# Decay matrices of a chunked delta rule built from running sums spread by DMA instead of TensorE products, in a one-layer hybrid decoder step

## The chip, the cores and the metric

One core of one Trainium2 chip runs the whole step. The metric is the device time of one execution in microseconds; the time of a kernel is the median over its runs. PE is TensorE's matmul, PEld its weight load, DVE VectorE, ACT ScalarE, POOL GpSimd, SP SyncE, which issues every DMA of this kernel from one in-order queue.

## What is computed

One layer over 512 prompt tokens behind 16 meta tokens, and over 8 sampled sequences of one token each. RMSNorm, one wide input projection, two mixers (gated DeltaNet in chunks, and stick-breaking attention, for the samples over 2048 cached keys each), gates, output projection, SwiGLU, final RMSNorm. The change touches the DeltaNet mixer, whose core for one chunk is:

```python
G = jnp.cumsum(g, axis=-1)
decay = jnp.exp(jnp.where(incl, G[..., :, None] - G[..., None, :], -jnp.inf))
a_mat = jnp.where(strict, beta[..., :, None] * jnp.einsum('bhid,bhjd->bhij', k, k) * decay, 0.0)
lmat = a_mat + jnp.eye(c, dtype=F32)
sol = lax.linalg.triangular_solve(lmat, rhs, left_side=True, lower=True, unit_diagonal=True)
qk = jnp.einsum('bhid,bhjd->bhij', q, k) * decay
```

and the last norm, `rmsnorm(hp[:, N_META:], norm_final)`. All arithmetic is float32. The kernel works on chunks of 128 tokens (four, and a fifth of 16), with 8 heads.

## The kernel before, in words

The order of the work is written out by hand for each engine, and semaphores tie the engines together. Projections run as tiles of 128 output columns (`tile_split`, L1090): a weight tile comes in by DMA (`w_load`, four slots), ScalarE rounds it (`split_hi`, L604), VectorE takes the rest (`split_lo`, L612), and TensorE multiplies the three products of the high and low parts (48 matmuls a tile at L1104). ScalarE or VectorE reads the tile out of PSUM, and only then may the next tile but one use those banks. SP issues the weights, the pages of the key and value caches (512 KB each), and all stores.

In order of time:

- 0 to 195 us: norm, queries, keys, values. `decays` (L1321) makes the running sums of the log decays per token and head by matmul, `exp_decays` (L1950) their exponentials.
- 195 to 306 us: attention over the prompt (`attend`), while VectorE multiplies cached keys of the samples (`k_page`, L2278). Behind it SP stores three buffers to DRAM in a row: the attention's output (`obdram`, L969) and the two parts of the normalised input (`nhdram`, `nldram`, L972 and L973), and then issues the next weight tile.
- 306 to 494 us: 24 tiles of the DeltaNet's key, query and value columns, with the short convolution on VectorE (L2359). In tiles 2 to 5 stand the strict decay matrices DR, one for each chunk: GpSimd masks the log decays (`decay_rows`, L2914), TensorE sums them over the chunk (`decay_blocks`, L1257, two matmuls of 512 columns each), ScalarE exponentiates (L1881, two instructions a chunk), GpSimd masks the result (`decay_mask`, L2842). After tile 13 follow the products of the keys (`products`, L1285), VectorE's multiplication by the decay (L2384) and its elimination of 32x32 blocks (L2397, L2400), whose result goes through DRAM into the buffers T and U (`put_inverse`, `get_inverse`, L878).
- 494 to 672 us: the chunk stage. For each chunk TensorE widens the inverse from blocks of 32 to 128 (`level_first`, L1413, and `level_second`, L1426 and L1430, with a copy by ScalarE between, L1972), makes the new values (L1459), the state's update (L1468), the chunk's own outputs (`own_products`, L1480) and, before the next chunk, the inclusive decay matrix DC (`decay_columns`: GpSimd L2914, TensorE L1378, ScalarE L1984, GpSimd L2842). GpSimd also squares the outputs for the norm (L3020). Between these, TensorE multiplies pages of cached values (`v_quad`, four pages each, L1138), and VectorE pages of keys of the last but one sample. SP issues a page when VectorE has released the slot three pages before, a quad when TensorE has used the quad before the last, and waits for the first item in its queue that isn't ready.
- 672 to 1307 us: z and gates, the rest of the samples' attention, merge, output projection, first half of the FFN.
- 1307 to 1453 us: eight tiles of the FFN's second half (22 blocks each). ScalarE squares each finished tile (`square`, L1743), TensorE sums the squares over the partitions by five small matmuls a tile into separate columns (`token_square_sum`, L1087), and at the end VectorE adds those columns (L2829). A transpose per tile (`to_tokens`, L1162) starts the final layout.

## Time and profile before

| what | value |
|---|---|
| median of 3 runs | 1462.84 us (1455.57 to 1469.28) |
| the profiled execution | 1455.1 us, span 1453.4 us |
| busy share of the span | PE 93%, PEld 85%, DVE 55%, ACT 35%, POOL 14% |
| DMA | 261.36 MB, 180 GB/s on average |
| mean granted TensorE clock | 0.971 of full speed |
| chain that ended last | PE 72%, issue 7%, DVE 7%, DMA 4%, ACT 4%, SP's queue 3% |

A matmul counts as busy from its start to its modelled end, and neighbours overlap, so a busy TensorE isn't one at its peak. An engine's idle time matters only where the chain that ended last runs through it, so each stage is read by itself.

### The profile page before, as it was taken

The page shows a single profiled execution, that of the slowest core. Times are in us where ns is not written, and L with a number is a line of the kernel's source. Part 1 is how long each engine was busy: PE and PEld are TensorE (multiplying, and loading weights), DVE is VectorE, ACT ScalarE, POOL GpSimd, SP SyncE. Part 2 cuts the span into 40 slices and gives each one's busy share as a digit, 9 for nine tenths or more (in the row PEclk, how much of TensorE's full clock was granted, in tenths as well). Part 3 has the DMA queues.
Part 4 walks back from the last instruction along what each step waited for, and adds up shares of the span by engine and source line. Part 5 has one row for each costly group of instructions (what it writes and reads, how often), then busy time and mean ns, then how long its engine had stood idle before and what let it go on. Part 6 is the DMA issues. An engine that isn't in the chain of part 4 may idle for free.

```text
span 1453.4 us, 28098 instructions
## 1 busy us (share of the span) xinstructions
PE 1357.6 (93%) x10686; PEld 1239.5 (85%) x10686; DVE 806.5 (55%) x2972; ACT 513.9 (35%) x782; POOL 203.7 (14%) x288
## 2 busy tenths in 40 slices
PE   6997979888999989978998899999999999999998
PEld 5997966677989878767886688898999999999998
DVE  5688739848988768675554422344544343432222
ACT  4323445627854322223223342223332223222112
POOL 1000002213320444301330000000211111100000
PEclk9999989999999999987999999999999999999999
DMA  8569845565533388879579898442333323323231
GB/s 309 148 237 299 293 158 194 174 231 167 159 109 95 105 289 294 313 263 293 185 224 324 307 311 292 131 146 70 92 88 96 94 87 100 90 85 94 80 93 72
DMA packets 255083, 261.36 MB, mean 180 GB/s; under 512 B 22529, under 2 KB 215179, under 8 KB 254405
## 3 DMA queue, kind: packets, MB, share of 16 engines
q1 hardware_dynamic: 254949, 259.57, 55.5%
q8 instruction: 85, 1.39, 0.4%
q14 instruction: 49, 0.40, 0.1%
HBM read 240.05 MB, written 19.68 MB: 179 GB/s over the span
## 4 chain that ended last, share of the span: by engine, by line
PE 72%; issue 7%; DVE 7%; DMA 4%; ACT 4%; SPq 3%; POOL 2%; POOLq 0%; ACTq 0%; DVEq 0%
PE ps L1104 58%; PE ps L1138 3%; DMA wring<-in_w_in 2%; DVE kring L2278 1%; POOL R L2842 1%; SPq L752 1%; PE ps L1585 1%; DMA wring<-in_cache_k 1%; DVE wring L2278 1%; PE ps L1413 1%; SPq L878 1%; SPq L816 1%; DMA xn<-in_cache_v 1%; PE ps L1426 1%; PE ps L1207 1%
## 5 line engine op out<-in xcount | busy, mean ns | idle before, releaser
L1104 PE MATMUL ps<-obT_split,wring_split 128*128 128x268 f32 (+2 forms) x1296 | 263.6, 285 | 0.0
L1104 PE MATMUL ps<-obT_split,qv_split 128*128 128x260 f32 (+2 forms) x1040 | 217.7, 291 | 8.2 <-DVE wring_split L616 6.1
L1104 PEld LDWEIGHTS ps<-obT_split,wring_split 128*128 128x128 f32 (+1 forms) x1296 | 201.1, 188 | 0.5
L616 DVE TENSOR_TENSOR wring_split<-wring,vring_split 128x1024 fp32r<-128x1024 f32 (+1 forms) x92 | 118.5, 1288 | 143.9 <-ACT vring_split L610 143.9
L1104 PE MATMUL ps<-obT_split,vring_split 128*128 128x260 f32 (+1 forms) x960 | 197.3, 287 | 0.8 <-issue 0.8
L1104 PE MATMUL ps<-xn_split,vring_split 128*128 128x260 f32 (+1 forms) x960 | 193.5, 283 | 0.0
L1104 PE MATMUL ps<-xn_split,qv_split 128*128 128x260 f32 (+2 forms) x912 | 186.2, 286 | 0.0
L1104 PEld LDWEIGHTS ps<-obT_split,qv_split 128*128 128x128 f32 (+1 forms) x1040 | 161.1, 189 | 28.8 <-issue 21.4
L616 DVE TENSOR_TENSOR wring_split<-wring,qv_split 128x1024 fp32r<-128x1024 f32 (+1 forms) x73 | 93.0, 1274 | 141.0 <-ACT qv_split L610 140.9
L1104 PEld LDWEIGHTS ps<-obT_split,vring_split 128*128 128x128 f32 x960 | 148.2, 188 | 3.6 <-issue 3.1
L1104 PEld LDWEIGHTS ps<-xn_split,vring_split 128*128 128x128 f32 x960 | 148.2, 188 | 0.1
L1104 PEld LDWEIGHTS ps<-xn_split,qv_split 128*128 128x128 f32 (+1 forms) x912 | 141.4, 188 | 0.4
L1104 PE MATMUL ps<-xn_split,wring_split 128*128 128x260 f32 x704 | 141.0, 282 | 0.0
L610 ACT ACTIVATE vring_split<-wring 128x1024 fp32r<-128x1024 f32 (+1 forms) x92 | 95.0, 1034 | 125.6 <-DMA wring<-in_w_ffn_out 89.3
L1770 ACT ACTIVATE R<-ps 128x536 f32<-128x536 f32 (+1 forms) x64 | 39.1, 611 | 216.6 <-PE ps L1104 216.6
L2278 DVE CUSTOM_DVE_ANT_0 kring<-kring,qv 128x128 f32<-128x128 f32 x480 | 111.5, 300 | 2.2 <-DMA kring<-in_cache_k 2.1
L1104 PE MATMUL ps<-R_split,vring_split 128*128 128x260 f32 x592 | 111.2, 285 | 0.7 <-DVE R L2811 0.7
L1104 PEld LDWEIGHTS ps<-xn_split,wring_split 128*128 128x128 f32 x704 | 108.6, 189 | 0.0
L610 ACT ACTIVATE qv_split<-wring 128x1024 fp32r<-128x1024 f32 (+1 forms) x73 | 76.1, 1044 | 60.3 <-DMA wring<-in_w_in 31.1
L1104 PE MATMUL ps<-R_split,wring_split 128*128 128x260 f32 x464 | 93.2, 282 | 0.0
L1104 PEld LDWEIGHTS ps<-R_split,vring_split 128*128 128x128 f32 x592 | 88.3, 190 | 0.9 <-DVE R L2811 0.9
L2278 DVE DVE_READ_ACCUMULATOR2_ANT dz<- 128x1 f32 x896 | 71.6, 80 | 0.0
(411 smaller groups left out, 2178.3 us busy)
## 6 DMA issues: line engine op xcount, KB each, us to landing
wring<-in_w_in SPq DMA_DIRECT2D x72, 512.0 KB, 5.5
kring<-in_cache_k SPq DMA_DIRECT2D x64, 512.0 KB, 5.3
wring<-in_w_ffn_in SPq DMA_DIRECT2D x44, 512.0 KB, 3.8
vring<-in_cache_v SPq DMA_DIRECT2D x40, 512.0 KB, 5.4
kring<-in_cache_v SPq DMA_DIRECT2D x40, 512.0 KB, 5.8
vring<-in_cache_k SPq DMA_DIRECT2D x24, 512.0 KB, 5.3
R<-in_cache_k SPq DMA_DIRECT2D x24, 512.0 KB, 7.0
obT<-in_cache_v SPq DMA_DIRECT2D x24, 512.0 KB, 5.5
```

The lines of the kernel that those rows point to most:

```text
L610: nc.scalar.activation(fr(w_part(w_high(p), p)), w_part(wring[:, p % RING, :], p), ACT.Copy).then_inc(w_hi, 1)
L616: nc.vector.tensor_tensor(fr(w_part(wlo[:, p % RING, :], p)), w_part(wring[:, p % RING, :], p), w_part(w_high(p), p), ALU.subtract).then_i ...
L752: return sp.value_load(ptab[0:1, b * PAGES + p:b * PAGES + p + 1], min_val=0, max_val=NPHYS - 1)
L816: sp.dma_start(ring[:, i:i + 1, :], io["cache_v"][bass.ds(row, 1), :, :].rearrange("a p n -> p a n"))\
L878: sp.dma_start(buf[o:o + 32, :, o:o + 32], xdram[i][r:r + 8, :].rearrange("h (i j) -> i h j", j=32)).then_inc(inv_state_in[c], 16)
L1104: last = mm(ps[0:m, 2 * (t % 2) + i, 0:n], fr(w), fr(x[k][:, a + i * n:a + i * n + n]), start=(k == 0 and w is w_h and x is hi), stop=(k = ...
L1138: m = mm(ps[32 * i:32 * i + 32, 6 + half, :], dw[:, b, 32 * g:32 * g + 32], ring[:, i, 512 * half:512 * half + 512], start=(g == 0), stop= ...
L1207: m = mm(ps[:, 3 + bank, col + q - a:col + b - a], lhs[:, :], sps[:, h % 2, f:f + b - q], start=(j == 0), stop=(j == len(parts) - 1))
L1413: m = mm(place(c, ("q1", s), h, P), Lm[s][:, h, :], U[:, h, :], start=True, stop=True)
L1426: m = mm(place(c, ("up", s), h, w), T[:, h, :], odd(QL[:, h:h + 1, :], s)[:, 0], start=True, stop=True)
L1770: go(halves(dst[:, first_token(t):TOKENS]), pair(t, m), func).then_inc(act_read, 1)
L2278: m = v.tensor_tensor_reduce(kh, kh, qh, 1.0, 0.0, ALU.mult, ALU.add, dz[:, b % 4, p * H + h:p * H + h + 1])
```

## The change

1. **The decay matrices lose their matmuls.** ScalarE copies the running sums G (and their negatives) out of PSUM; TensorE transposes them once (`cumulative_rows`), ScalarE writes them to a small buffer, and SP stores it to DRAM (`gdram`, one row of 8 heads times 128 tokens for each chunk). For each matrix SP then loads that row into all 128 partitions (`decay_rows`, 512 KB written; 8 KB for the last chunk). GpSimd puts plus or minus 1e30 where the mask is zero, and ScalarE exponentiates in place, one instruction a head, with the token's own sum as bias. Gone are `decay_rows` on GpSimd, `decay_blocks` and `decay_columns` on TensorE. ScalarE's exponentials of DR stand one tile later.
2. **The two stores of the normalised input** are cut into four and issued during attention.
3. **level_first** multiplies only the 64 odd columns a head; ScalarE copies 256 columns a group in place of 512, and the even half of its buffer is zeroed once.
4. **The outputs' squares** move from GpSimd to ScalarE.
5. **The last norm's sum of squares**: GpSimd adds the squares of tiles 0 to 6, and TensorE sums over the partitions twice (the sum, and tile 7), where it did so eight times.

```diff
+            def decay_rows(c, dst):
+
+                n = chunk(c)
+                return sp.dma_start(dst[0:n, :, 0:n], gdram[c:c + 1, :].rearrange("a (h j) -> a h j", h=H)[:, :, 0:n]
+                                    .to_broadcast([n, H, n]))
+
+            def decay_columns(c):
+
+                if c == 0:
+                    sp.wait_ge(k_used, K_CHUNKS)
+                elif c == 1:
+                    sp.wait_ge(g_pool, POOL_AT[0, ("L", 64), 1])
+                else:
+                    sp.wait_ge(g_pe, PE_AT[c - 2, "o2", 1])
+                decay_rows(c, DC[c % 2]).then_inc(dc_in[c % 2], 16)
...
+                        sp.wait_ge(ab_a, 13)
+                        sp.dma_start(gdram.rearrange("c (h j) -> (c h) j", h=H), gT).then_inc(rows_out, 16)
+                    if s == 2 and j in (1, 2):
+                        if j == 1:
+                            sp.wait_ge(rows_out, 32)
+                        for c in ((0, 1), (2, 3, 4))[j - 1]:
+                            decay_rows(c, DR[c]).then_inc(row_in, 16)
...
+                        if i in (3, 6):
+                            k = 4 * (i == 6)
+                            sp.dma_start(nhdram[:, k:k + 4, :], obT2[:, k:k + 4, :]).then_inc(ob_out, 16)
+                        if i in (9, 12):
+                            k = 4 * (i == 12)
+                            sp.dma_start(nldram[:, k:k + 4, :], xn2[:, k:k + 4, :]).then_inc(ob_out, 16)
                     sp.wait_ge(s_o, H)
                     sp.dma_start(obdram[:, :, :], qbT[:, :, META:LP]).then_inc(ob_out, 16)
-                    sp.wait_ge(g_lo, KT)
-                    sp.wait_ge(xt_tail, 4)
-                    sp.dma_start(nhdram[:, :, :], obT2[:, :, :]).then_inc(ob_out, 16)
-                    sp.dma_start(nldram[:, :, :], xn2[:, :, :]).then_inc(ob_out, 16)
                 if s == 4:
+                    decay_columns(0)
...
+                    decay_columns(2)
...
+                    decay_columns(3)
...
+                    decay_columns(4)
...
                 for t in range(TT):
                     n, a = kept_rows(t), META + t * P
-                    m = mm(ps[0:n, 4, KT * t + k:KT * t + k + 1], sq2[:, k % 2, a:a + n], ones[:, 0:1], start=True, stop=True)
+                    m = mm(ps[0:n, 4, 2 * t + i:2 * t + i + 1], (sq2[:, 1, :] if i else sqacc)[:, a:a + n], ones[:, 0:1],
+                           start=True, stop=True)
...
-                for g in G2:
-                    o = ps[0:n, 5, 64 * g:64 * g + 64] if c == 4 else ps[0:n, 6 + g, 0:4 * n]
-                    mm(o, tri_le[0:n, 0:n], gms[c % 2][0:n, 4 * g:4 * g + 4, 0:n], start=True, stop=True)\
-                        .then_inc(dr_mm, 1)
...
-                        for h in heads(g):
-                            m = mm(place(c, "dc", h, n), gm[0:n, h, 0:n], tri_le[0:n, 0:n], start=True, stop=True)
-                        m.then_inc(g_pe, 1)
...
-                            after("act", 0, "dc", g)
+                            wait_read(pe, T_SEG + 5 * KT - 2)
...
-                            m = mm(place(c, ("q1", s), h, P), Lm[s][:, h, :], U[:, h, :], start=True, stop=True)
+                            m = mm(place(c, ("q1", s), h, P // 2), Lm[s][:, h, :], odd(U[:, h:h + 1, :], s)[:, 0],
+                                   start=True, stop=True)
...
-                    if d < TT:
-                        decay_columns(d)
...
-                    token_square_sum(n - 1)
-            token_square_sum(KT - 1)
+            token_square_sum(0)
+            token_square_sum(1)
...
-            def decay_blocks(c):
+            def decay_exps(c, dst, sums, sign, sig):
 
                 n = chunk(c)
                 for g in G2:
-                    act.wait_ge(dr_mm, 2 * TT if c == 4 else 2 * c + g + 1)
-                    src = ps[0:n, 5, 64 * g:64 * g + 64] if c == 4 else ps[0:n, 6 + g, 0:4 * n]
-                    go(DR[c][0:n, 4 * g:4 * g + 4, 0:n], src.rearrange("p (h j) -> p h j", h=4), ACT.Exp)\
-                        .then_inc(dr_ex, 1)
+                    for h in range(4 * g, 4 * g + 4):
+                        m = go(dst[0:n, h, 0:n], dst[0:n, h, 0:n], ACT.Exp, scale=sign,
+                               bias=sums[0:n, H * c + h:H * c + h + 1])
+                    m.then_inc(sig, 1)
+
+            def decay_blocks(c):
+
+                act.wait_ge(dr_ok, 2 * c + 2)
+                decay_exps(c, DR[c], tmp1, -1.0, dr_ex)
...
-                    nc.scalar.copy(QL[:, 4 * g:4 * g + 4, :], wide(c, ("q1", s), g, P)).then_inc(g_act, 1)
+                    nc.scalar.copy(odd(QL[:, 4 * g:4 * g + 4, :], 32),
+                                   ps[:, chunk_bank(c, ("q1", s), g), 0:256].rearrange("p (h b s) -> p h b s", h=4, s=32))\
+                        .then_inc(g_act, 1)
...
-                    for g in G2:
-                        after("pe", c, "dc", g)
-                        go(DC[c % 2][0:n, 4 * g:4 * g + 4, 0:n], wide(c, "dc", g, n), ACT.Exp).then_inc(g_act, 1)
+                    after("pool", c, "cm", 1)
+                    decay_exps(c, DC[c % 2], tmp2, 1.0, g_act)
...
+                    if c:
+                        after("dve", c - 1, "ss")
+                    else:
+                        after("pool", 1, ("L", 64), 1)
+                    after("dve", c, "o", 1)
+                    go(osq[0:n, :, :], O[0:n, :, :], ACT.Square).then_inc(g_act, 1)
...
-                        if 3 <= n <= 6:
-                            decay_blocks(n - 3)
-                        if n == 6:
+                        if 4 <= n <= 7:
+                            decay_blocks(n - 4)
+                        if n == 7:
                             decay_blocks(4)
...
-                return g_.tensor_tensor(dst[0:n, :, 0:n], tri_gt[0:n, 0:n].unsqueeze(1).to_broadcast([n, H, n]),
-                                        per_head(gP[0:n, H * c:H * c + H], n), ALU.mult)
...
+                pool.wait_ge(row_in, 16 * (1 + TT))
                 for g in G2:
-                    pool.wait_ge(dr_ex, 2 * c + g + 1)
                     d = DR[c][0:n, 4 * g:4 * g + 4, 0:n]
-                    keep(d, d, [[0, 4], [-1, n]], 0, 1, ALU.is_gt).then_inc(dr_ok, 1)
+                    keep(d, d, [[0, 4], [-1, n]], 0, 1, ALU.is_gt, -NEG).then_inc(dr_ok, 1)
...
+                pool.wait_ge(dc_in[c % 2], 16 * (c // 2 + 1))
-                    after("act", c, "dc", g)
                     d = DC[c % 2][0:n, 4 * g:4 * g + 4, 0:n]
-                    keep(d, d, [[0, 4], [1, n]], 0, -1).then_inc(g_pool, 1)
...
+                if c + 1 < TT:
+                    decay_columns(c + 1)
...
-                g_.tensor_tensor(osq[0:n, :, :], O[0:n, :, :], O[0:n, :, :], ALU.mult).then_inc(g_pool, 1)
-                if c + 1 < TT:
-                    decay_columns(c + 1)
-                if c + 2 < TT:
-                    after("pe", c + 1, "dc", 1)
-                    decay_rows(c + 2, gm).then_inc(g_pool, 1)
...
+            for k in range(1, KT - 1):
+                pool.wait_ge(sq_ready, KT + k + 1)
+                if k >= 2:
+                    pool.wait_ge(ffn_pool, FFN_ADDS + FT + k - 1)
+                g_.tensor_tensor(kept(sqacc), kept(sqacc), kept(sq2[:, k % 2, :]), ALU.add).then_inc(ffn_pool, 1)
```

What SP's queue held behind attention before (L969 to L973 the three stores, L602 a weight tile, L752 the read of a page's number):

```order
L969 DMA obdram<-R 1024x1x512 [waits s_o]
L972 DMA nhdram<-obT_split 128x4288 [waits xt_tail,g_lo]
L973 DMA nldram<-xn_split 128x4288
L602 DMA wring<-in_w_in 128x8x128 [waits w_used]
L752 TENSOR_LOAD ptab [waits k_used]
```

and now (L849 the loads of the running sums, to DR of chunks 0 to 4):

```order
L1000 DMA obdram<-R 1024x1x512 [waits s_o]
L603 DMA wring<-in_w_in 128x8x128 [waits w_used]
...
L603 DMA wring<-in_w_in 128x8x128 [waits w_used]
L849 DMA R<-gdram 128x1024 [waits rows_out]
L849 DMA R<-gdram 128x1024
L603 DMA wring<-in_w_in 128x8x128 [waits w_used]
L849 DMA R<-gdram 128x1024 x2
L849 DMA lvl<-gdram 16x8x16
```

The two stores of the normalised input no longer stand ahead of the weight tile, and five loads stand behind the next two.

SP's queue in the chunk stage, where the inverse of chunk 2 is fetched (L878), before (L755 is a page of keys):

```order
L878 DMA vring<-xdram 32x8x32 [waits tu_zero]
L878 DMA vring<-xdram 32x8x32 x7
L752 TENSOR_LOAD ptab [waits k_used]
L752 ISA x2
L755 ISA
L755 DMA wring<-in_cache_k 128x1024
```

and now (L894 fetches the inverse, L849 loads the running sums for DC of chunk 2):

```order
L894 DMA vring<-xdram 32x8x32 [waits tu_zero]
L894 DMA vring<-xdram 32x8x32 x7
L849 DMA qv<-gdram 128x1024 [waits g_pe]
L752 TENSOR_LOAD ptab [waits k_used]
L752 ISA x2
L755 ISA
L755 DMA wring<-in_cache_k 128x1024
```

A load that waits for TensorE's `own_products` of chunk 0 (g_pe) now stands ahead of the next pages and quads; the same holds for chunk 3 (after chunk 1) and chunk 4 (after chunk 2).

GpSimd in chunk 0, from the masks of the next chunk's inverse (L2949), before (L3020 squares, L2842 masks DC, L2914 masks log decays, L2934 and L2935 zero T and U):

```order
L2949 TENSOR_TENSOR kring<-R,lvl 128x512 [waits g_pe] x2
L3020 TENSOR_TENSOR R<-qv 128x1024 [waits g_pool,g_dve]
L2842 AFFINE_SELECT R<-R 128x512 [waits g_act] x2
L2914 TENSOR_TENSOR R<-tri_gt,small 128x1024 [waits g_pe]
L2949 TENSOR_TENSOR kring<-R,lvl 128x512 [waits g_pe] x2
L2934 MEMSET vring 128x1024 [waits g_pe]
```

and now (L2970 the masks of the inverse, L2869 the mask of DC of chunk 1):

```order
L2970 TENSOR_TENSOR kring<-R,lvl 128x512 [waits g_pe] x6
L2869 AFFINE_SELECT R<-R 128x512 [waits dc_in1]
L2869 AFFINE_SELECT R<-R 128x512
L2955 MEMSET vring 128x1024 [waits g_pe]
L2956 MEMSET vring 128x1024
L2970 TENSOR_TENSOR kring<-R,lvl 128x512 [waits g_pe] x4
```

Squares and log decays are gone from GpSimd's order there, and DC's mask stands before the zeroing, with a wait for its DMA instead of for ScalarE.

## Rows read from the trace of the kernel before

**Rows 1.** Busy time by stretch: us, five engines (instructions), TensorE clock, DMA share, GB/s.
```profile
core 0: us, PE busy (x) PEld busy (x) DVE busy (x) ACT busy (x) POOL busy (x), PEclk, DMA share, GB/s
...
326.00:360.00 34.00, 28.05 (x182) 23.69 (x182) 29.33 (x107) 23.14 (x35) 12.46 (x14) 0.95 0.54 161
360.00:417.00 57.00, 53.30 (x391) 49.06 (x389) 49.53 (x160) 48.93 (x75) 20.52 (x20) 1.00 0.54 166
417.00:494.50 77.50, 77.33 (x592) 71.28 (x592) 71.39 (x203) 29.42 (x44) 9.42 (x18) 0.98 0.29 78
...
570.00:605.00 35.00, 31.68 (x264) 24.39 (x263) 23.45 (x76) 7.49 (x14) 17.89 (x37) 0.95 0.97 345
...
1307.50:1453.40 145.90, 141.53 (x1176) 140.55 (x1176) 38.15 (x47) 32.47 (x41) 1.30 (x1) 0.99 0.28 85
```

**Rows 2.** Timeline of SP after attention: start us, us, line, DMA, count.
```profile
305.64 0.64 SPq L969 DMA_DIRECT2D obdram<-R  x1
...
308.18 1.23 SPq L602 DMA_DIRECT2D wring<-in_w_in  x1
```

**Rows 3.** Timeline of ScalarE (ACT), three places; idle before and its releaser in brackets.
```profile
326.91 1.06 ACT L610 ACTIVATE qv_split<-wring 128x1024 fp32r<-128x1024 f32 x1 [13.40 <-DMA wring<-in_w_in]
...
349.36 1.06 ACT L1881 ACTIVATE R<-ps 128x512 f32<-128x512 f32 x2
...
566.25 2.18 ACT L2010 ACTIVATE qv<-ps,small 128x128 f32<-128x128 f32 x8 [5.93 <-PE ps L1445]
```

**Rows 4.** Timeline of TensorE (PE), two places.
```profile
329.44 0.49 PE L1104 MATMUL ps<-obT_split,qv_split 128*128 128x268 f32 x2 [3.40 <-DVE wring_split L616]
...
517.80 3.76 PE L1413 MATMUL ps<-vring,kring 128*128 128x128 f32 x16 [1.20 <-ACT qv L1984]
```

**Rows 5.** Groups of TensorE by form, 303 to 380 us: busy, mean ns, idle before.
```profile
L1257 PE MATMUL ps<-R,tri_le 128*128 128x512 f32 x16 | 8.8, 679 | 1.9 <-ACT R L1881 1.9
...
L1257 PE MATMUL ps<-R,tri_le 16*16 16x64 f32 x4 | 0.4, 217 | 0.7 <-POOL R L2914 0.7
```

**Rows 6.** Chain that ended last, chunk stage: start us, us, what.
```profile
502.05 1.79 PE ps L1378 x16
...
588.04 8.74 DMA xn<-in_cache_v
...
607.82 1.79 PE ps L1413 x16
...
613.45 1.79 PE ps L1378 x16
615.23 1.73 PE ps L1426 x16
...
630.30 11.64 DMA wring<-in_cache_k
...
661.45 1.89 POOL R L3020
```

**Rows 7.** Timeline of VectorE (DVE), 541 to 548 us.
```profile
541.26 0.28 DVE L2278 CUSTOM_DVE_ANT_0 wring<-wring 128x128 f32<-128x128 f32 x1
...
541.68 1.97 DVE L2278 CUSTOM_DVE_ANT_0 wring<-wring 128x128 f32<-128x128 f32 x1
...
547.19 0.74 DVE L2511 TENSOR_TENSOR vring<-vring,ps 128x256 f32<-128x256 f32 x2
```

**Rows 8.** Timeline of GpSimd (POOL), 541 to 547 us.
```profile
541.48 2.03 POOL L3020 TENSOR_TENSOR R<-qv 128x1024 f32<-128x1024 f32 x1 [2.95 <-DVE qv L2562]
...
544.76 1.93 POOL L2914 TENSOR_TENSOR R<-tri_gt,small 128x1024 f32<-128x1024 f32 x1
```

**Rows 9.** DMA issues in the chunk stage: KB each, us from issue to landing.
```profile
xn<-in_cache_v SPq DMA_DIRECT2D x24, 512.0 KB, 6.1
...
wring<-qdram SPq DMA_DIRECT2D x1, 512.0 KB, 3.9
```

**Rows 10.** Timeline of TensorE in the last projection.
```profile
1339.29 1.07 PE L1087 MATMUL ps<-ones,obT 128*128 128x1 f32 x10
```

149 lines of the change are left out of this document (64 added, 85 removed).

## Prediction

> **What bounds the kernel now.** The table by stretches comes first. TensorE is busy for 141.53 of the last 145.9 us and for 77.33 of the 77.5 us before 494.5 [rows 1]: there a removed matmul shortens the kernel, unless another engine takes its place. Between 326 and 360 us it is busy for 28.05 of 34 us, so something else is waited for, and in 570 to 605 us, within the chunk stage, the DMA engines are busy for 0.97 of the time: there bytes compete with everything. The timelines then name the waits. At 329.44 TensorE has stood for 3.40 us for a weight tile [rows 4]; ScalarE, which rounds that tile, had waited 13.40 us for its DMA [rows 3], and SP issued that DMA at 308.18, behind three stores that began at 305.64 [rows 2]. In the chunk stage the chain of waits is read: it changes hands between matmuls, VectorE and DMAs (a quad of values lands 8.74 us after its issue at 588.04, a page of keys 11.64 us after 630.30) and late in the stage it passes through GpSimd's square at 661.45 [rows 6].
>
> The sum is made against the profiled execution, 1455.1 us: its span of 1453.4 and 1.7 around it. That is 7.7 us under the median of 1462.84, about at the fastest run. I carry the difference in us over to the median.
>
> **Projection tiles, 306 to 494 us: -13, between -15.2 and -7.** The 16 records of the wide `decay_blocks` and the four small ones cost 8.8 + 0.4 = 9.2 us of TensorE and stood behind idle time of 1.9 + 0.7 = 2.6 us [rows 5]. Both go, since no matmul takes their place in these tiles. The wait of 3.40 us for the weight tile goes too: of three stores ahead of it one is left, and attention, beside which the others now run, needs nothing from SP's queue soon. Together -15.2. What is late next is ScalarE. Two wide exponentials took 1.06 us; eight instructions of 128 columns with a bias took 2.18 [rows 3], the nearest row to the new form. That is +1.1 a chunk, some +5 for four chunks and the small fifth. Most lies in ScalarE's idle time (34 - 23.14 = 10.9 us, then 57 - 48.93 = 8.1 us [rows 1]), but each burst of 2.2 us can delay the reading of a tile out of PSUM or a weight's rounding, and I let 2.2 us of it through: -13. If ScalarE passed on all 5 and the 3.40 us came back behind the one store, it would be -7 (15.2 - 5 - 3.4 = 6.8).
>
> The five loads into DR are costed at nothing. The nearest transfer, 512 KB into `wring` from `qdram`, landed in 3.9 us [rows 9]; they are issued in tiles 1 and 2, GpSimd wants them a tile later, and in these stretches the DMA engines are busy 0.54 of the time [rows 1]. If that cover failed, GpSimd's masks would come late, and behind them only the products after tile 13 wait, some 80 us on. VectorE, busy 71.39 of the 77.5 us after the products, is the engine on which a further gain here would end; its work starts when the products are there, so it moves forward with them.
>
> **Chunk stage, 494 to 672 us: -5.5, between -13 and +4.** Off the chain:
> - The matmuls of DC: 1.79 us a chunk (at 502.05 and 613.45) [rows 6]. Two of the four I count, -3.6: those of chunks 1 and 2 lie ahead of the quad whose landing TensorE awaits at about 597, and a saving in front of a landing ends in a longer wait.
> - The wait of `level_first` for the exponential of DC, 1.20 us at 517.80 [rows 4]: -1.2, since the last exponential that TensorE must see is now one of the projection's.
> - GpSimd's squares and log decays. From 541.26 to 547.19 VectorE makes eight products of a page; an undisturbed one takes 0.28 us, the one at 541.68 takes 1.97 [rows 7], and it ends together with GpSimd's square of 2.03 us from 541.48; the log decays at 544.76 (1.93 us) are alike [rows 8]. Eight at 0.28 would need at most 2.2 of the 5.9 us. I take -3 of the 3.7, as the masks of DC and of the inverse stay on GpSimd.
> - The last square, 1.89 us on GpSimd at 661.45 [rows 6], becomes one ScalarE instruction of 1024 columns, 1.06 us in the rounding's row [rows 3]: -0.8.
>
> Against these 8.6 us stand four loads of 512 KB. At 345 GB/s [rows 1] 0.524 MB take 1.5 us each, 6 in all, of which the first, before 500 us, and half of the rest may be hidden: I take +3.1, with -5.5 left. They wait in SP's queue, ahead of pages and quads. The load for chunk 2 waits for `own_products` of chunk 0, which TensorE had finished before VectorE's reads at 541; in the queue it stands after the inverse of chunk 2, later than that. So the wait should be over on arrival. At the ends: nothing of the loads felt and all four matmuls gained, -8.6 - 3.6 = -12.2, with VectorE's last 0.7 -13; only -2 gained and all 6 us paid, +4.
>
> `level_first` loses half its columns, and one rule speaks on it. In this trace 16 matmuls of 128 columns (L1413) take 1.79 us and 16 of 64 columns (L1426) 1.73 [rows 6]: 0.06 us for 16, 0.5 us for all 128, mostly hidden; I count 0. The Trainium skill, "TensorE: Matmul & The Clock Gate", section "Back-to-back issue gap", has successive matmuls spaced by their columns, 134 cycles at 128 and about 60 at up to 64; the estimate by it is -3.9 us. The two rows disagree with it, and the measurement decides. ScalarE's halved copies help where TensorE waits for them, which I leave out of the sum, and in exchange leave out ScalarE's eight exponentials a chunk (2.18 against 1.06).
>
> **Last projection: -6.2, between -6.5 and -4.** Each `token_square_sum` holds TensorE for 1.07 us [rows 10]. Eight become two; six at 1.03 (the overlap with the next matmul taken off) are 6.2 us on an engine that is busy 97% of the stretch [rows 1]. GpSimd's additions have 1.30 us of other work there. The bound of -4 is a last addition that TensorE awaits for some 2 us (by the nearest GpSimd row, 2.03 us for 1024 columns).
>
> **The first stages: +0.5, between 0 and +2.** Transposes, ScalarE's copies of the sums and a small store stand between projection tiles; by the small matmuls' 217 ns [rows 5] two or three of them make half a us.
>
> Sum: -13 - 5.5 - 6.2 + 0.5 = -24.2, so the profiled execution becomes 1430.9 us, and the median 1438.6; I say 1439, 1.65% faster.
>
> **The rivals.** *The queue turns against the change (slower).* Each load for DC waits for work of TensorE, and each page and quad is behind it. If a load sat at the queue's head until a quad could only be issued after TensorE had run out, each of chunks 1 to 3 would pay a landing of 8.74 us [rows 6] and about 3.3 us of issue and slot waits, the size of TensorE's largest wait of this kind, 3.40 [rows 4]: 12 x 3 = 36 us, against -18.7 elsewhere: +17, 1480. It decides from some 8 us of added wait a chunk (24 in all, more than what is gained outside). For it: DMA at 0.97 in 570 to 605. Against: by the order of the queue the wait is over before SP gets there.
>
> *ScalarE and the DMA engines take the gain (no change).* Per-head exponentials delay tiles so that the first stage gives only -7, the loads eat the chunk stage whole (0), the tail gives -6, the first stages cost +1: -12, 1451. For it: ScalarE is busy 48.93 of 57 us after 360 [rows 1]. Against: the exponentials go before that, mostly, where 10.9 us are free.
>
> *The chunk stage gains its full 13 (more).* VectorE freed of GpSimd at every chunk lets SP's slots come free earlier and quads land earlier: -15 - 13 - 6.5 = -34.5, 1428. For it: slowed page products, and a chain that passes from VectorE into SP's queue. Against: a DMA share of 0.97 leaves little to bring forward.
>
> **How the numbers follow.** I give the forecast 0.58, with its own range of 1432 to 1446; no change 0.20; more 0.15; slower 0.07. A measurement of this kernel tells about 1% (15 us) from no change, so faster means under 1448. The forecast and the larger gain lie there, 0.73; beside 0.20 within 1% and 0.07 slower. The range from 1425 to 1455 leaves out the slower rival, the outer half of the larger gain and the upper end of the no-change case.
>
> **What would show it.** In the trace after: no L1257 or L1378 forms on TensorE, and the wait before the tile at 329 under 1 us (if it is still over 2, the one store that is left was enough to hold the weights); the products starting some 13 us earlier; ScalarE's idle time from 326 to 417 shorter by about 5. In the chunk stage, page products at 0.28 us behind the copy of the outputs, no wait of SP longer than 2 us at a DC load, and quads' median landing still near 6.1 us [rows 9]; a landing of 8 or more, or TensorE waits before quads that grow, would be the rivals. In the tail, the periods of the tiles after the first each shorter by about 1 us. A stage from 494 to 672 that isn't at least 2 us shorter, or products less than 8 us earlier, would make the prediction wrong.

## The result and the profile after

The median went from 1463.4 us (12 runs, 1455.6 to 1469.3) to 1453.2 us (12 runs, 1443.3 to 1457.2): a ratio of 0.9926, with a 95% interval of 0.9904 to 0.9947. That is 10.2 us faster, where 24.2 were forecast: the sign was right, the size less than half of it. By the prediction's own line (faster means under 1448 us) it is the case that it called "ScalarE and the DMA engines take the gain", to which it gave 0.20.

The profiled execution after took 1453.35 us (span 1451.3), the middle of its runs. The one before was the fastest of its twelve, and a second profile of the kernel before (below, `before_again`) has a span of 1459.7 us. The stages are compared with that one too.

The table by stretches of the kernel after, cut at its own marks (columns as in [rows 1]):

```profile
core 0: us, PE busy (x) PEld busy (x) DVE busy (x) ACT busy (x) POOL busy (x), PEclk, DMA share, GB/s
...
326.00:365.40 39.40, 30.76 (x239) 29.61 (x239) 31.32 (x127) 34.83 (x75) 7.95 (x15) 0.93 0.55 169
365.40:412.70 47.30, 43.82 (x306) 39.63 (x306) 37.06 (x103) 39.53 (x59) 15.38 (x15) 0.95 0.48 143
...
553.70:592.10 38.40, 33.78 (x280) 26.58 (x281) 24.80 (x98) 11.08 (x29) 13.42 (x35) 0.95 0.89 314
...
1311.90:1451.30 139.40, 134.91 (x1116) 134.31 (x1116) 38.09 (x46) 32.50 (x41) 9.17 (x7) 0.99 0.29 89
```

ScalarE, busy for 23.14 of 34 us in [rows 1], now has 34.83 of 39.4 us, and behind it 39.53 of 47.3: in the first of these two stretches it is the fullest engine. The last projection is as full as before and, from its first matmul, 6.4 us shorter (145.8 to 139.4).

TensorE's timeline of the kernel after, at the marks that divide the stages (start, us, line; in brackets the idle time before and what ended it):

```profile
306.38 0.49 PE L1140 MATMUL ps<-obT_split,vring_split 128*128 128x268 f32 x2 [0.83 <-issue]
...
365.41 3.75 PE L1290 MATMUL ps<-vring,ones 128*128 128x512 f32 x4 [8.65 <-ACT vring L1916]
...
412.74 3.84 PE L1307 MATMUL ps<-R 128*128 128x128 f32 x32 [3.51 <-POOL R L2951]
...
491.64 2.66 PE L1425 MATMUL ps<-vring,kring 128*128 128x64 f32 x16 [2.24 <-DMA vring<-xdram]
...
553.69 3.18 PE L1174 MATMUL ps<-xn,dw 128*32 128x512 f32 x16 [2.66 <-DMA xn<-in_cache_v]
...
592.12 3.41 PE L1174 MATMUL ps<-xn,dw 128*32 128x512 f32 x16 [4.14 <-DMA xn<-in_cache_v]
...
637.87 3.57 PE L1461 MATMUL ps<-qv,R 128*16 128x128 f32 x16 [6.11 <-DVE R L2500]
...
668.89 0.77 PE L1140 MATMUL ps<-obT_split,qv_split 128*128 128x260 f32 x2 [2.70 <-DVE wring_split L617]
...
1311.87 0.51 PE L1140 MATMUL ps<-R_split,vring_split 128*128 128x260 f32 x2 [0.89 <-DVE R L2838]
```

The wait of 3.40 us for weights at 329 [rows 4] is gone, and so are the forms of L1257 [rows 5] and L1378 [rows 6]. In their place stands one wait of 8.65 us at 365.41 for ScalarE. The products (L1307 here, L1285 before) start at 412.74, 106.4 us behind the first tile at 306.38; before it was 111.2. In the chunk stage TensorE waits 2.66 and 4.14 us for quads of values, where before it was 3.3 once.

All runs are told by seven stretches, each from one mark of TensorE's timeline to the next: (A) first projection tile to products; (B) to the first `level_first`; (C) to the tenth quad, the one that lands late; (D) to the end of the wait for VectorE in the last chunk; (E) to the next projection (the z tiles); (F) to the sixth quad behind it, the first there that TensorE waits for; (T) last projection to the end. What lies between F and T takes 529 to 532 us in all of them.

| kernel | A | B | C | D | E | F | T | ratio to before, 95% |
|---|---|---|---|---|---|---|---|---|
| before | 111.2 | 80.5 | 99.4 | 47.9 | 26.8 | 105.4 | 145.8 | |
| before_again | 111.2 | 80.6 | 100.0 | 47.8 | 30.3 | 106.5 | 145.8 | |
| after | 106.4 | 78.9 | 100.5 | 45.8 | 31.0 | 111.7 | 139.4 | 0.9926 (0.9904 to 0.9947) |
| stores_alone | 103.9 | 80.8 | 100.0 | 48.8 | 25.3 | 107.4 | 145.8 | 0.9927 (0.9901 to 0.9952) |
| tail_alone | 110.2 | 80.8 | 100.2 | 51.6 | 27.0 | 105.6 | 139.4 | 0.9957 (0.9932 to 0.9981) |
| stores_tail | 103.9 | 80.9 | 99.5 | 48.3 | 30.2 | 106.5 | 139.5 | 0.9918 (0.9883 to 0.9953) |
| stores_old | 113.6 | 80.3 | 100.4 | 47.7 | 31.0 | 107.8 | 139.5 | 1.0002 (0.9976 to 1.0027) |
| wide_dr | 102.9 | 80.4 | 99.1 | 45.3 | 31.0 | 106.3 | 139.5 | 0.9881 (0.9853 to 0.9910) |
| dc_later | 106.3 | 80.9 | 99.6 | 52.0 | 31.0 | 108.0 | 139.5 | 0.9936 (0.9907 to 0.9965) |
| dc_small | 105.7 | 80.9 | 99.8 | 52.2 | 31.0 | 106.6 | 139.5 | 0.9929 (0.9901 to 0.9956) |
| weights_first | 105.9 | 81.9 | 101.4 | 46.7 | 31.0 | 107.6 | 139.5 | 0.9933 (0.9908 to 0.9957) |
| pool_first | 103.2 | 80.1 | 99.8 | 51.7 | 31.0 | 105.9 | 139.4 | 0.9901 (0.9866 to 0.9936) |
| exps_late | 102.7 | 82.0 | 101.6 | 45.9 | 31.0 | 107.5 | 139.5 | 0.9881 (0.9849 to 0.9912) |
| late_first | 96.0 | 81.3 | 99.2 | 50.8 | 27.2 | 106.4 | 140.3 | 0.9889 (0.9854 to 0.9923) |
| warm_late | 102.7 | 81.4 | 97.4 | 50.7 | 31.0 | 105.2 | 139.4 | 0.9893 (0.9859 to 0.9927) |
| quad_half | 106.5 | 81.2 | 91.6 | 45.0 | 27.3 | 113.3 | 139.4 | one run |

Stretches A and T repeat within about 1 us in one form of the kernel. D, E and F differ by 6 to 8 us between these profiles, D and E with the clock that TensorE was granted (rows below), so one profile says little of them; a sum over stages is only as good as these.

### The profile page after: what moved, and what is told of

It is laid out like the page before. It is cut to its first block, busy times and chain, and to the rows that moved or that the text cites. A ratio compares the mean times of both kernels' runs of the same rounds, so it can differ in the third digit from the quotient of the medians.

```text
span 1451.3 us, 27870 instructions
## 1 busy us (share of the span) xinstructions
PE 1349.4 (93%) x10527; PEld 1231.0 (85%) x10527; DVE 795.1 (55%) x2972; ACT 528.8 (36%) x850; POOL 178.6 (12%) x280
## 4 chain that ended last, share of the span: by engine, by line
PE 71%; DVE 8%; issue 7%; DMA 5%; SPq 4%; ACT 4%; POOL 1%; POOLq 0%; ACTq 0%; DVEq 0%
PE ps L1140 57%; PE ps L1174 4%; DVE kring L2305 2%; DMA wring<-in_w_in 2%; SPq L752 1%; DMA xn<-in_cache_v 1%; DVE R L2386 1%; PE ps L1598 1%; POOL R L2869 1%; PE ps L1442 1%; DVE wring_split L617 1%; DMA wring<-in_cache_k 1%; PE ps L1425 1%; SPq L755 1%; PE ps L1496 1%
## 5 line engine op out<-in xcount | busy, mean ns | idle before, releaser
L617 DVE TENSOR_TENSOR wring_split<-wring,qv_split 128x1024 fp32r<-128x1024 f32 (+1 forms) x73 | 90.6, 1241 | 139.4 <-ACT qv_split L611 139.3
L1140 PE MATMUL ps<-R_split,vring_split 128*128 128x260 f32 x592 | 111.2, 285 | 0.9 <-DVE R L2838 0.9
L1140 PEld LDWEIGHTS ps<-R_split,wring_split 128*128 128x128 f32 x464 | 71.5, 188 | 0.0
```

The costliest lines, as they stand in the source:

```text
L617: nc.vector.tensor_tensor(fr(w_part(wlo[:, p % RING, :], p)), w_part(wring[:, p % RING, :], p), w_part(w_high(p), p), ALU.subtract).then_i ...
L1140: last = mm(ps[0:m, 2 * (t % 2) + i, 0:n], fr(w), fr(x[k][:, a + i * n:a + i * n + n]), start=(k == 0 and w is w_h and x is hi), stop=(k = ...
```

## The experiments

**A second profile of the kernel before** (no edit).

> The kernel before, for a second profile. The first one was the fastest of its 12 runs (1455.6 against a median of 1463.4 us), and its TensorE clock stays high from 645 us on (0.84 at 655 us) where the kernel after has 0.50 up to 660 us. Theory: that was a lucky run, and a second profile has the low clock too: about 1462 us, a clock of 0.96, and a stage from 637 to 715 us that is 4 to 8 us longer. Rival: the low clock belongs to the change, and this profile is again near 1456 with 0.97.

1461.5 us, span 1459.7, clock 0.966: the theory held. Stretch A repeats to 0.01 us. E and F grow by 3.4 and 1.1 us. So some of the small difference between the two first spans (1453.4 and 1451.3) was the luck of the profile before; against this one the kernel after is 8.4 us shorter, near the 10.2 of the medians.

**The two easy parts alone.** Both are the kernel before with one part of the diff: the four smaller stores beside attention (`stores_alone`), or the squares added by GpSimd (`tail_alone`).

> The kernel before with part 2 alone (the two stores of the normalised input in four pieces beside attention). Theory: TensorE's wait of 3.4 us at 330 goes, but the decay matrices' matmuls with their waits and then ScalarE keep the rest, so the products start at most 2 us earlier than 111.2 us after the first tile, and the kernel is less than 3 us faster. Rival, as forecast: the wait goes and stays gone, 3.4 us or more at the products.

> The kernel before with part 5 alone (GpSimd adds the squares of tiles 0 to 6, TensorE sums twice). Theory: the tail's gain stands alone and whole, since TensorE has nothing else to wait for there: the stretch from the first matmul of the last projection to the end is 139.4 us, as after the change, in place of 145.8, and the kernel is 6.4 us (0.44%) faster. Rival: a part of the tail's gain comes with the earlier parts (the clock, the FFN's start), then it is under 5 us.

The tail came as expected, whole and alone: T is 139.4 us with part 5 and 145.8 without it, in every run (late_first 140.3), and the kernel 0.43% faster. The stores gave what the rival said (3.4 us or more), and twice its figure: 7.3 us at the products, with the decay matrices still on TensorE. TensorE's timeline of `stores_alone`, first tile and products:

```profile
306.10 0.48 PE L1108 MATMUL ps<-obT_split,vring_split 128*128 128x268 f32 x2 [0.86 <-issue]
...
410.02 5.47 PE L1289 MATMUL ps<-R 128*128 128x128 f32 x32 [3.55 <-POOL R L2934]
```

From 306.10 to 410.02 are 103.9 us, for 111.2 before. The one late weight tile had delayed more than its own 3.40 us. TensorE's next wait for ScalarE, 1.9 us ahead of the decay matmuls [rows 5], went with it, and the rest is the clock. Stretch A of `before` and two pieces of 5 us in it, then A of `stores_alone` (columns as in [rows 1]):

```profile
305.82:417.01 111.19, 101.53 (x722) 91.66 (x723) 83.68 (x277) 75.02 (x115) 37.24 (x37) 0.98 0.62 201
...
335.82:340.82 5.00, 3.36 (x6) 1.60 (x7) 4.32 (x5) 4.91 (x9) 2.94 (x4) 0.72 0.75 222
340.82:345.82 5.00, 5.00 (x40) 5.00 (x39) 3.58 (x11) 3.58 (x5) 1.75 (x1) 0.94 0.00 1
...
306.10:410.02 103.92, 99.48 (x722) 90.93 (x723) 82.98 (x277) 75.35 (x115) 34.36 (x37) 1.00 0.56 173
```

Before, TensorE stood idle for 9.66 us of A and needed 101.53 us for its matmuls; here it is 4.44 and 99.48 us for the same number. So 5.2 of the 7.3 us are waits, and 2.1 go with the clock, which had fallen behind the waits and is 1.00 throughout here. By its ratio, part 2 alone is as fast as the whole change.

**Both together, and the change without the stores.**

> The kernel before with parts 2 and 5 alone (stores beside attention, squares added by GpSimd); the decay matrices stay on TensorE. Theory: these two parts are the whole gain and the rest of the change costs: 7 us at the products and 6.4 in the tail, so 0.988 of the time before, faster than the change by some 0.4%. Rival: the decay matrices from DMA are worth something, then this kernel is no faster than the change (0.9926 or above).

> The kernel after without part 2 (the two stores again in a row behind attention). Theory: the rest of the change is worth only the tail, less what ScalarE and the low clock behind the chunk stage cost: the products start some 110 to 113 us after the first tile, and the kernel takes 0.996 to 1.000 of the time before. Rival, as forecast: with the decay matmuls gone the products still start 8 us or more earlier than 111.2, and the kernel stays under 0.993.

`stores_old` is the decisive one: everything but part 2, tail included, and the ratio is 1.0002. The tail's 6.4 us are there (T 139.5), so the decay matrices from DMA, with the rest of parts 1, 3 and 4, cost about as much. Its timeline:

```profile
307.21 0.49 PE L1136 MATMUL ps<-obT_split,vring_split 128*128 128x268 f32 x2 [0.86 <-issue]
...
330.74 0.79 PE L1136 MATMUL ps<-obT_split,qv_split 128*128 128x268 f32 x2 [5.05 <-DVE wring_split L617]
...
373.52 3.75 PE L1286 MATMUL ps<-vring,ones 128*128 128x512 f32 x4 [7.91 <-ACT vring L1912]
...
420.79 5.46 PE L1303 MATMUL ps<-R 128*128 128x128 f32 x32 [3.55 <-POOL R L2947]
```

The products start 113.6 us after the first tile: without any decay matmul in these tiles, 2.4 us later than before. At 330.74 TensorE waits 5.05 us for the same late weights, and at 373.52 again 7.91 us for ScalarE. `stores_tail` came out at 0.9918, where 0.988 was expected; its interval (from 0.9883) just leaves that out and holds the change's 0.9926, so by time it can't be told from the change. By stages A is 103.9 for 106.4. The rows of A in `stores_tail`, then in the kernel after:

```profile
305.03:408.92 103.89, 99.48 (x723) 90.91 (x723) 83.01 (x277) 75.33 (x115) 34.71 (x37) 1.00 0.56 173
...
306.38:412.74 106.36, 94.20 (x703) 88.86 (x703) 79.36 (x277) 82.07 (x145) 24.25 (x32) 0.95 0.60 189
```

With the decay matmuls gone TensorE is busy for 5.3 us less and idle for 7.8 us more (4.41 to 12.16). ScalarE has 6.7 us more to do.

**ScalarE's exponentials.** In the kernel after, two wide instructions a chunk, without the token's own sum:

```diff
-                decay_exps(c, DR[c], tmp1, -1.0, dr_ex)
+                for g in G2:
+                    d = DR[c][0:n, 4 * g:4 * g + 4, 0:n]
+                    go(d, d, ACT.Exp, scale=-1e-28).then_inc(dr_ex, 1)
```

> The kernel after, with the strict decay matrices exponentiated in two wide instructions a chunk by a constant scale, without the token's own sum (so the decay of the inverse is left out). Theory: the gain of the projection tiles is lost to ScalarE, whose eight exponentials a chunk took 2.46 us and stand on the chain at 361 to 365 us; then TensorE's wait of 8.65 us before the key norms shrinks to 5 us or less, the products start 3 to 6 us earlier than at 412.7, and the kernel is 3 to 6 us faster than the change (about 1448). Rival: VectorE and the weight tile that SP issues behind a page are the bound there; then the products start less than 1.5 us earlier.

ScalarE's timeline of the kernel after, ahead of TensorE's long wait:

```profile
337.06 2.46 ACT L1891 ACTIVATE R<-R,small 128x128 f32<-128x128 f32 x8
...
357.41 1.06 ACT L611 ACTIVATE vring_split<-wring 128x1024 fp32r<-128x1024 f32 x1 [1.07 <-DMA wring<-in_w_in]
358.49 1.28 ACT L1740 ACT_TABLE_LOAD   x1
...
360.68 2.43 ACT L1891 ACTIVATE R<-R,small 128x128 f32<-128x128 f32 x8
363.01 1.68 ACT L1891 ACTIVATE lvl<-lvl,small 16x16 f32<-16x16 f32 x8
364.60 1.23 ACT L1916 ACTIVATE vring<-ps,epsc 128x512 f32<-128x512 f32 x2
```

Eight exponentials of 128 columns take 2.46 us, for 2.18 in the row that I had used [rows 3] and 1.06 for the two wide ones; the small chunk's eight take 1.68. From 357.41, when the weights arrive, to 364.60, when the logarithms of the key norms (L1916) free the banks that TensorE wants, ScalarE is busy without a break, and 4 us of that are exponentials of chunks 3 and 4. With the wide ones:

```profile
306.27 0.48 PE L1140 MATMUL ps<-obT_split,vring_split 128*128 128x268 f32 x2 [0.86 <-issue]
...
361.93 3.75 PE L1290 MATMUL ps<-vring,ones 128*128 128x512 f32 x4 [5.33 <-ACT vring L1919]
...
409.13 5.47 PE L1307 MATMUL ps<-R 128*128 128x128 f32 x32 [3.52 <-POOL R L2954]
```

The wait fell to 5.33 us (5 or less was expected) and the products start 102.9 us after the first tile, 3.5 us earlier than in the kernel after: the theory of ScalarE holds, for some 3.5 us. ScalarE is busy here for 75.69 us of A, about as in `stores_tail` (75.33), whose A is 103.9. So with ScalarE's work as before, the removal of the decay matmuls was worth 1.0 us.

**What else held the weights.** SP's timeline of the kernel after (pages of keys, L755, and a weight tile, L603):

```profile
348.59 2.05 SPq L755 DMA_DIRECT2D kring<-in_cache_k  x2
350.69 0.43 SPq L603 DMA_DIRECT2D wring<-in_w_in  x1
```

The weight tile was issued at 350.69 behind two pages, which waited for VectorE until 348.6. `weights_first` issues the pages one loop pass later; `pool_first` does this too, and lets GpSimd subtract the token's own sum, so that two wide exponentials a chunk are enough:

```diff
+                        late = {(2, 5): [], (2, 6): K_ISSUE[2, 5] + K_ISSUE[2, 6]}
-                        for b, p in K_ISSUE.get((s, j), []):
+                        for b, p in late.get((s, j), K_ISSUE.get((s, j), [])):
                             k_page(b, p)
```

> The kernel after, with the two pages of keys of tile 5 issued behind the weight tile of the next loop pass instead of ahead of it. In the kernel after, SP stood at these pages until VectorE released their slots (348.6), the weight tile behind them was issued at 350.7 and landed 6.7 us later, and TensorE stood 8.65 us until 365.4. Theory: that queue is the larger half of what was lost in the projection tiles; then the wait falls to 4 us or less, the products start 3 to 5 us earlier than 106.3 us after the first tile, and the kernel is 3 to 5 us faster than the change. Rival: ScalarE alone is the bound there (its exponentials and key norms); then the products start less than 1 us earlier.

> The kernel after with both: the weight tile ahead of the two pages, and the strict decay matrices by two wide exponentials a chunk, for which GpSimd first subtracts the token's own sum (one instruction of 1024 columns a chunk); the computation is whole. Theory: ScalarE's share (3.5 us, from the run with wide exponentials) and the queue's (3 to 5) add up: the products start 6 to 9 us earlier than 106.3 us after the first tile, the kernel takes 0.980 to 0.985 of the time before. Rival: one cover hides the other, or GpSimd's subtraction slows VectorE: 4 us or less.

The queue alone gave 0.5 us (A 105.9, wait 7.47 us): a miss. The rival was right, ScalarE was the bound. `pool_first` gave 3.2 us (A 103.2), about what the wide exponentials give by themselves. Neither 6 us nor 0.985 was reached; the rival (4 us or less) was right, and which of its two reasons holds stays open.

**The exponentials where ScalarE is idle.** Chunks 2, 3 and 4 in tile 14, behind the key norms:

```diff
-                        if 4 <= n <= 7:
+                        if 4 <= n <= 5:
                             decay_blocks(n - 4)
-                        if n == 7:
-                            decay_blocks(4)
+                        if n == 14:
+                            for c in (2, 3, 4):
+                                decay_blocks(c)
```

> The kernel after, with the exponentials of the strict decay matrices of chunks 2, 3 and 4 moved behind the norms of the keys, to tile 14, where ScalarE stood idle for 8.5 us; nothing is left out. Theory: ScalarE's order is the bound of the projection tiles up to the products; 6.6 us of its work leave the stretch, TensorE's wait of 8.65 us falls below 5, the products start 3.5 us or more earlier than 106.3 us after the first tile, and nothing is lost behind them (VectorE wants chunk 2 some 10 us later): 0.988 to 0.991. Rival: the late exponentials hold VectorE's products up and the gain is given back before the chunk stage (78.9 us from the products to its start grow by 3 us).

```profile
413.07 4.79 ACT L1891 ACTIVATE R<-R,small 128x128 f32<-128x128 f32 x16
417.77 1.68 ACT L1891 ACTIVATE lvl<-lvl,small 16x16 f32<-16x16 f32 x8
422.98 0.62 ACT L1781 ACTIVATE R<-ps 128x536 f32<-128x536 f32 x1 [3.53 <-PE ps L1140]
```

The 6.5 us of exponentials now stand between 413 and 419.5, and ScalarE still waits 3.53 us for TensorE behind them. A is 102.7, 3.6 us less than in the kernel after, as expected. B is 82.0: against the 78.9 of the kernel after these are the 3 us of the rival, against the 80.1 to 81.9 of the other runs of the changed form 0.1 to 1.9 us, so some of the gain may be given back. The time, 0.9881 of before with nothing left out, says that most stays. Now ScalarE waits for the weight tile:

```profile
358.19 1.06 ACT L611 ACTIVATE vring_split<-wring 128x1024 fp32r<-128x1024 f32 x1 [4.37 <-DMA wring<-in_w_in]
```

So the order of pages and weights was tried once more, on top of this (the edit of `weights_first`).

> The kernel with the late exponentials, and the two pages of tile 5 issued behind the next weight tile. With the exponentials out of the way ScalarE waited 4.37 us for that weight tile (until 358.2). Theory: now the queue is the bound, where it was not before: TensorE's wait of 4.27 us before the key norms falls below 2.5, the products start 1.5 to 3.5 us earlier than 102.7 us after the first tile, and the kernel takes 0.986 or less of the time before. Rival: VectorE, whose page products come later too, takes its place; less than 1 us.

```profile
306.88 0.49 PE L1141 MATMUL ps<-obT_split,vring_split 128*128 128x268 f32 x2 [0.83 <-issue]
...
402.86 6.38 PE L1308 MATMUL ps<-R 128*128 128x128 f32 x32 [3.98 <-POOL R L2953]
```

Now it pays: 96.0 us, 6.7 less than `exps_late` and 15.2 less than before, about twice the upper end of what was expected. TensorE's wait before the key norms is gone altogether. The rows of A in `exps_late`, then in `late_first`:

```profile
307.61:410.33 102.72, 94.94 (x702) 89.60 (x702) 79.47 (x277) 74.55 (x120) 24.97 (x32) 0.96 0.62 195
...
306.88:402.86 95.98, 92.00 (x703) 87.84 (x703) 79.97 (x277) 74.83 (x121) 27.86 (x32) 0.99 0.66 209
```

3.8 of the 6.7 us are idle time (7.78 to 3.98) and 2.9 are busy time for the same matmuls, at a clock of 0.99 for 0.96. What gave 0.5 us alone gives 6.7 once ScalarE is free. The medians don't show it: 1442.7 us for 1459.1 of before in the same runs (0.9889, 0.9854 to 0.9923), where `exps_late` had 1443.8 for 1459.3. The two profiled executions are 7.6 us apart in span (1439.6 and 1447.2), but that of `exps_late` was the slowest of its four. By their ratios both versions take 1.1 to 1.2% less than the kernel before. Against the change they weren't run in one series, and the intervals of both overlap that of the change; the stages speak for it, the times leave it open.

**The chunk stage.** In `dc_later` the loads for chunks 2 and 3 stand one quad later in SP's queue; in `dc_small` they carry one head of eight.

```diff
                     get_inverse(2)
-                    decay_columns(2)
                     chunk_pages(4, 6)
                     v_quad(4)
+                    decay_columns(2)
```

> The kernel after, with the loads of the running sums for chunks 2 and 3 issued one page group and one quad later in SP's queue. Theory: at these loads SP stood waiting for own_products of two chunks before (2.0 us until 533.35 and 2.9 until 570.2) with pages and quads behind it, and TensorE pays before the quads at 553.7 and 592.1 (2.7 and 4.1 us); then these waits fall by 2 us each and the stage from 491.6 to 637.9 is 3 to 5 us shorter than 146.3. Rival: the quads' landing is set by the DMA engines' load, and the stage shrinks by less than 1 us.

> The kernel after, with one head in eight loaded for each inclusive decay matrix (64 in place of 512 KB; the other heads exponentiate old data by a scale of almost 0, so the outputs' decay is left out). The waits and the order of SP's queue stay. Theory of bytes: 4 loads by 0.46 MB at 300 GB/s and more are 6 us of DMA time in a stage where it is short; the stage from 491.6 to 637.9 becomes 3 to 6 us shorter. Theory of the queue: bytes cost little, the stage is shorter by less than 1.5 us, since the wait of SP stays.

What SP waited for, of all its waits in this stage of the kernel after (us in total, times, longest):

```profile
engine line waited for: us in total, times, longest us
SPq L849 <- PE ps L1496: 13.0, 3, 8.2
```

So SP did stand at these loads for 13.0 us, against the forecast that "the wait should be over on arrival". But neither edit shortened C by more than 0.9 us (99.6 and 99.8 for 100.5). The theory of the queue missed its 3 to 5 us in `dc_later`, and the theory of bytes its 3 to 6 in `dc_small`. The stage that both expectations name, C and D together, even grew from 146.2 to 151.6 and 152.0 us, by the clock at the start of D. The first 10 us of D in the kernel after, then in `dc_later`:

```profile
592.12:602.12 10.00, 10.00 (x75) 7.32 (x76) 3.30 (x21) 1.88 (x8) 0.00 (x0) 0.85 1.00 391
...
594.48:604.48 10.00, 10.00 (x46) 7.08 (x47) 0.75 (x2) 0.00 (x0) 0.00 (x0) 0.50 0.99 384
```

The clock stayed low there in six kernels, of the old form and of the new, and these are the six with a D of 50.7 us or more. The longest of SP's waits, 8.2 us until 608.5, is for the load of chunk 4 and lies in D. No run moved that load, so what this wait costs stays open.

Last, half the bytes of ten quads:

```diff
-                    sp.dma_start(ring[:, i:i + 1, :], io["cache_v"][bass.ds(row, 1), :, :].rearrange("a p n -> p a n"))\
+                    w = 512 if 2 <= n < N_EARLY else D
+                    sp.dma_start(ring[:, i:i + 1, 0:w],
+                                 io["cache_v"][bass.ds(row, 1), :, :].rearrange("a p n -> p a n")[:, :, 0:w])\
```

> The kernel after, with half the bytes in the quads 2 to 11 of the values (the other columns stay from an earlier quad, so the samples' attention is not computed). Theory: the chunk stage up to the tenth quad is set by the quads (SP's queue and the DMA engines), which is why 100 us of it stayed 100 us with fewer matmuls; then TensorE's waits before quads (2.7 and 4.1 us) go, and the stretch of 100.5 us becomes 94 to 97 us, now bound by TensorE. Rival: VectorE's chain bounds it; then it stays within 1.5 us of 100.5.

```profile
495.75 2.00 PE L1427 MATMUL ps<-vring,kring 128*128 128x64 f32 x16 [1.77 <-DMA vring<-xdram]
...
587.35 1.92 PE L1176 MATMUL ps<-xn,dw 128*32 128x512 f32 x16 [0.73 <-DMA xn<-in_cache_v]
```

From 495.75 to 587.35 are 91.6 us, 8.9 less than 100.5. In all other kernels, before and after, C lies between 97.4 and 101.6. 91.6 us is below the 94 to 97 that were expected, in one run. There TensorE is idle for 6.3 us of C, for 11.4 in the kernel after, and the clock is 0.94 for 0.91. From before to after TensorE's busy time in C fell by 2.9 us (91.9 to 89.1) and its idle time grew by 3.9 (7.5 to 11.4): what the matmuls gave up became waiting. So the bytes of the quads, or the load that they put on the other transfers, hold that stretch more than matmuls, GpSimd's squares or the order of the queue.

**The clock behind the chunk stage.** In `warm_late` (on top of `exps_late`) the last chunk's transposes of values are repeated within TensorE's wait:

```diff
-                        for h in heads(g):
+                        for h in list(heads(g)) * (5 if c == 4 else 1):
```

> The kernel with the late exponentials, and the eight transposes of the last chunk's values made five times over into the same place (32 more, some 4 us of TensorE, all inside its wait of 6 us for VectorE). In all runs of the changed form TensorE then works at the lower clock for some 24 us and the stretch to the next projection takes 31.02 us, where before it took 25 to 30. Theory: the new form leaves TensorE with less work around this wait, and its low clock behind it is the price; with the filler the granted clock behind the wait is above 0.6 and the stretch falls to 25 to 29 us. Rival: the clock behind the wait doesn't hang on that work; it stays 0.50 and 31.0 us.

The granted clock (the third number from the end) in the kernel after, then in `before_again`, each behind the wait for VectorE:

```profile
637.90:647.90 10.00, 8.95 (x40) 5.78 (x41) 6.52 (x17) 2.46 (x5) 0.00 (x0) 0.50 1.07 335
647.90:657.90 10.00, 10.00 (x47) 7.59 (x47) 2.92 (x9) 2.79 (x9) 0.00 (x0) 0.50 0.89 258
```

```profile
646.10:656.10 10.00, 8.90 (x48) 5.79 (x49) 6.56 (x17) 2.92 (x6) 0.00 (x0) 0.67 1.06 331
656.10:666.10 10.00, 9.24 (x42) 6.73 (x40) 3.59 (x10) 2.22 (x8) 0.00 (x0) 0.50 1.05 301
```

And in `warm_late`, around the end of the wait at 638.66:

```profile
635.00:640.00 5.00, 2.40 (x23) 1.86 (x22) 4.15 (x20) 0.00 (x0) 0.00 (x0) 1.00 0.34 86
640.00:645.00 5.00, 2.72 (x14) 1.96 (x11) 4.93 (x16) 1.08 (x3) 0.00 (x0) 0.50 1.18 316
```

The filler held the clock at 1.00 (2.4 GHz) through the wait, but it fell to 0.50 (1.2 GHz) right behind it, and E took 31.03 us again. The rival was right. The filler was of transposes only; matmuls of another kind were not tried. E is 31.0 in nine of eleven runs of the changed form (27.2 and 27.3 in `late_first` and `quad_half`) and 25.3 to 30.3 in five of the old one: on average 30.3 and 27.9. If that difference belongs to the change, it is 2.4 us of the loss; what decides between the values stays open.

## Why the prediction was right or wrong

**Last projection: right.** Forecast -6.2, measured -6.4, in every kernel that has the part.

**Projection tiles: wrong in the main step.** The forecast credited 9.2 us of decay matmuls and 2.6 us of their waits, "since no matmul takes their place in these tiles", and took 2.2 us off for ScalarE: -13, with -7 as the bad end. Measured -4.8 at the products, and -6.4 at the start of the chunk stage (A and B), where 1.6 us come from a B of 78.9 us that no other run of the changed form has (80.1 to 82.0, for 80.5 before). The step that failed is the first one: the time of matmuls was credited because TensorE did them, in a stretch where its own rows had it busy for 28.05 of 34 us, while VectorE had 29.33 and ScalarE's order and its wait of 13.40 us decided. Taking the matmuls away this way gave no gain: with the stores as before (`stores_old`), A is 2.4 us longer, not 9.6 shorter, and with the new stores on both sides (`stores_tail` and the kernel after) it is 2.5 us longer. TensorE had 5.3 us less to do and waited 7.8 us more, mostly in one wait of 8.65 us for ScalarE. With ScalarE's work as before (`wide_dr`) the removal was worth 1.0 us. Only with ScalarE's exponentials and the pages ahead of the weights both out of the way (`late_first`) is A 7.9 us shorter than in `stores_tail`. The new order of pages was not tried with the decay matmuls in place, so how much of the 7.9 us is theirs stays open. The term for the stores was mis-sized the other way: 3.40 us counted, 7.3 measured alone, with the second wait and the lower clock behind it. Sum: -7.3 + 2.4 = -4.9, and -4.8 was measured. ScalarE's extra time was also short: 2.46 us a chunk and 1.68 for the small one are 11.5 us for 4.6 before, +6.9 where I had +5. Where its "idle time" lay mattered too: the free 8.5 us were behind the products, in tile 14, not between the exponentials and the key norms, and using them there gave 3.6 us (`exps_late`). The five loads into DR, costed at nothing, were not tested by themselves; ScalarE's only wait for GpSimd's masks ahead of the key norms is 0.31 us.

**Chunk stage: wrong.** Forecast -5.5; C is the same within the spread, D + E 76.8 for 78.1 in `before_again` and 74.7 in the first profile. The forecast did say that "a saving in front of a landing ends in a longer wait", and applied it to two of the four matmul groups; it held for all that lay in front, also the 1.20 us wait and VectorE's slowed page products. These did become fast (eight at 0.21 us apart behind the outputs' copy), to no effect on C, which ends with a quad's landing. The four loads were priced by bytes at 3.1 us, and `dc_small` shows that their bytes cost nothing in C that can be measured. The place of the loads in SP's queue was misread: the inverse of chunk 2 is fetched at 532.6 in the kernel before, ahead of the end of `own_products` of chunk 0 (540.6), not behind it. Here that changed nothing.

**Small steps, in the chain of the kernel after** (L1425 is the halved `level_first`, L2042 ScalarE's square):

```profile
602.88 1.73 PE ps L1425 x16
...
659.53 1.06 ACT R L2042
```

The last square took 1.06 us as priced. Sixteen matmuls with 64 columns took 1.73 us, as the rows of before had it [rows 6], so halving them was worth the 0.06 us and not the 0.5 that the estimate from "TensorE: Matmul & The Clock Gate" of the Trainium skill (section "Back-to-back issue gap") makes of sixteen. That section of the Trainium skill gives its table for the isolated matmul, without time for a weight load, and says that a stream of pairs of load and matmul is paced by both. Here each of the 128 matmuls of L1413 has a weight load of its own, so the table was misapplied. The first tile started at 306.38 for 305.82, near the +0.5 forecast; but that mark moves between 305.0 and 308.1 from run to run, so it proves nothing.

**The rivals.** The queue that turns against the change: the waits came (13.0 us), a price isn't seen in C, and what the wait of 8.2 us in D costs stays open. ScalarE and the DMA engines: this is what happened, by its first half. Its terms of -7, 0, -6 and +1 stand against -4.8 (-6.4 with B), about 0, -6.4 and nothing measurable.

**The sign** came from parts 2 and 5: A and T are 4.8 and 6.4 us shorter, the medians 10.2, and without part 2 the ratio is 1.0002. The decay matrices by DMA, with parts 3 and 4, cost about what the tail gave.

## What to carry to other kernels

Before matmuls are credited, look at who ends the waits in that stretch: on an engine that waits for another their removal can become waiting (here 1.0 us was left of the 9.2 counted for the matmuls), and moving their work to the engine that is full costs more. A late transfer can cost more than the wait that TensorE shows: 3.40 us here were 7.3, with the next wait (1.9 us) and the clock that fell behind them (2.1 us). Two covers of one stretch are found one after the other: an edit that gives nothing alone (0.5 us) can give 6.7 once the first cover is away, so try it again on top.

## What the runs showed of the hardware that was not expected

One and the same stretch of TensorE's work differs by 6 to 7 us between these profiles with its granted clock: 25 to 31 us behind the last chunk, 45 to 49 or 51 to 52 between the tenth quad and the last chunk's wait. Keeping TensorE busy with transposes in its wait held the clock at 1.00 (2.4 GHz) there, and it still fell to 0.50 (1.2 GHz) for the stretch behind, so the filler saved nothing. A wait in the projection tiles cost its own length and then 2 to 3 us more at the lower clock: 2.1 of 7.3 us in `stores_alone`, 2.9 of 6.7 in `late_first`.
